# The last projection with tokens in partitions: residual transposed into PSUM, products of 256 columns added on it, norm and output by token tile

**Profiler page.** How to read it: one execution, slowest core, us unless ns; L and a number is a source line. 1 busy time by engine, 2 the same in 40 slices (tenths; PEclk the granted TensorE clock), 3 DMA queues, 4 the chain that set the end, 5 groups by cost and what they waited for, 6 DMA issues and landing times.

```text
span 1245.8 us, 16589 instructions
## 1 busy us (share of the span) xinstructions
PE 1214.3 (97%) x5568; PEld 986.4 (79%) x5568; DVE 629.5 (51%) x854; ACT 486.7 (39%) x715; POOL 553.1 (44%) x311
## 2 busy tenths in 40 slices
PE   7899899999999999999999999999999999999997
PEld 5677678888888888888877887788888888888876
DVE  6589855432134413466387422266677136622654
ACT  5234634533222222244465432344455234322344
POOL 4393123444444344455423545654355444443441
PEclk9899999999999999999999999999999999999999
DMA  6732113332433333234320223434233333333211
GB/s 189 148 90 87 35 36 100 101 88 80 119 97 90 100 102 93 72 89 118 102 68 27 78 82 101 118 102 118 77 92 105 100 100 88 98 102 102 84 51 68
DMA packets 219505, 115.14 MB, mean 92 GB/s; under 512 B 4195, under 2 KB 217921, under 8 KB 219457
## 3 DMA queue, kind: packets, MB, share of 16 engines
q1 hardware_dynamic: 219441, 114.50, 31.9%
q10 hardware_dynamic: 16, 0.00, 0.0%
HBM read 112.39 MB, written 2.10 MB: 92 GB/s over the span
## 4 chain that ended last, share of the span: by engine, by line
issue 43%; PE 28%; POOL 20%; DVE 4%; ACT 2%; DMA 1%; POOLq 1%; SPq 0%; DVEq 0%; ACTq 0%
PE ps L1170 27%; POOL w_lo L466 19%; DVE sq_sum L790 1%; ACT w_hi L546 1%; DVE mid L1016 1%; DMA w_stage<-in_w_in 1%; DVE mid L783 1%; POOL mid L459 1%; DVE mid L1026 1%; ACT mid L681 0%; DVE h_lo L795 0%; ACT g_hi L686 0%; SPq L373 0%; ACT mid L678 0%; DVE rs L805 0%
## 5 line engine op out<-in xcount | busy, mean ns | idle before, releaser
L466 POOL TENSOR_TENSOR w_lo<-w_stage,w_hi 128x1024 fp32r<-128x1024 f32 x218 | 535.0, 2464 | 666.3 <-ACT w_hi L546 666.2
L1170 PE MATMUL ps<-h_hi,w_hi 128*128 128x512 f32 x1104 | 438.5, 397 | 1.8 <-POOL w_lo L466 1.1
L1170 PE MATMUL ps<-h_hi,w_lo 128*128 128x512 f32 x1104 | 431.3, 391 | 0.0
L1170 PE MATMUL ps<-h_lo,w_hi 128*128 128x512 f32 x1104 | 430.9, 390 | 0.0
L546 ACT ACTIVATE w_hi<-w_stage 128x1024 fp32r<-128x1024 f32 x218 | 227.0, 1056 | 367.9 <-PE ps L1170 364.1
L1170 PEld LDWEIGHTS ps<-h_hi,w_hi 128*128 128x128 f32 x1104 | 208.1, 188 | 51.2 <-issue 7.3
L1170 PEld LDWEIGHTS ps<-h_lo,w_hi 128*128 128x128 f32 x1104 | 208.2, 189 | 44.4 <-issue 2.2
L1170 PEld LDWEIGHTS ps<-h_hi,w_lo 128*128 128x128 f32 x1104 | 207.9, 188 | 44.0
L1170 PE MATMUL ps<-g_hi,w_hi 128*128 128x512 f32 x544 | 212.0, 390 | 2.0 <-DVE g_lo L1028 1.9
L1170 PE MATMUL ps<-g_lo,w_hi 128*128 128x512 f32 x544 | 211.7, 389 | 0.0
L1170 PE MATMUL ps<-g_hi,w_lo 128*128 128x512 f32 x544 | 211.6, 389 | 0.0
(11 more groups left out here) (141 smaller groups left out, 686.2 us busy)
## 6 DMA issues: line engine op xcount, KB each, us to landing
w_stage<-in_w_up SPq DMA_DIRECT2D x66, 512.0 KB, 3.8
w_stage<-in_w_in SPq DMA_DIRECT2D x50, 512.0 KB, 3.9
w_stage<-in_w_down SPq DMA_DIRECT2D x32, 512.0 KB, 3.6
w_stage<-in_w_gate SPq DMA_DIRECT2D x22, 512.0 KB, 3.8
w_stage<-in_w_out SPq DMA_DIRECT2D x16, 512.0 KB, 3.5
w_stage<-in_w_down SPq DMA_DIRECT2D x16, 384.0 KB, 3.1
mid<-in_x SPq DMA_DIRECT2D x8, 256.0 KB, 6.3
w_stage<-in_w_attn_branch SPq DMA_DIRECT2D x8, 256.0 KB, 2.7
```

Of the source, the lines that this page charges most:

```text
L466: pool.tensor_tensor(w_lo[:, s, c], w_stage[:, s, c], low_of(w_hi[:, s, c]), ALU.subtract).then_inc(w_lo_ready, 1)
L1170: ins = pe.matmul(bank(par if banks is None else banks, m), a, b, start=first and i == 0, stop=last and i == 2)
```

**Timings so far.**

| | us |
|---|---|
| time, median of 3 runs | 1248.16 (1247.87 to 1249.33) |
| the profiled execution's own time | 1247.56 |
| its span | 1245.8 |
| TensorE products busy | 1214.3 (97%) |
| TensorE weight loads busy | 986.4 (79%) |
| VectorE busy | 629.5 (51%) |
| ScalarE busy | 486.7 (39%) |
| GpSimd busy | 553.1 (44%) |

**Task.**

```python
def rms_norm_2(x, g):
    xf = x.astype(jnp.float32)
    y = xf * lax.rsqrt(jnp.mean(xf * xf, axis=-1, keepdims=True) + NORM_EPS)
    return (y * g.astype(jnp.float32)).astype(x.dtype)

def second_block(x, ..., w_down, final_norm):
    h = x
    for l in range(DEPTH):
        ...
        h = h + jnp.einsum("bsd,de->bse", merged, w_out[l])
        hn = rms_norm_2(h, ffn_norm[l])
        up = causal_depthwise_conv(jnp.einsum("bsd,df->bsf", hn, w_up[l]), ffn_conv_w[l])
        gate, val = jnp.split(up, 2, axis=-1)
        h = h + jnp.einsum("bsf,fd->bsd", jax.nn.silu(gate) * val, w_down[l])
    return rms_norm_2(h, final_norm)
```

**Change tried.** The down projection of the last hidden group (6 chunks) is computed with tokens in partitions. The residual is transposed into all eight PSUM banks (four token tiles, two halves of 512 features), and the products, with the hidden activations' 128x128 block held and 256 weight columns moving, are accumulated on top. There are 4 panels x 4 tiles x 6 chunks x 3 = 288 products of 256 columns where there were 144 of 512. ScalarE squares each finished bank with an accumulated sum; the gain is a row loaded into all partitions; VectorE multiplies the first half by the gain while the second half's products run; the root, the reciprocal and the second half's scaling are done for each tile, and each tile's halves leave as two transfers of 256 KB.

```diff
@@ -119,7 +121,7 @@
 
         for name, a in (("norm1", norm1_g[0]), ("norm2", norm2_g[0]), ("mix", mix_norm_2[0]),
-                        ("ffn", ffn_norm_2[0]), ("final", final_norm_2), ("b_in", b_in_2[0]),
+                        ("ffn", ffn_norm_2[0]), ("b_in", b_in_2[0]),
                         ("pool", pool_scale[0])):
             vector_rows(name, 0, a.rearrange("(r c) -> r c", c=P))
         vector_rows("conv", 0, conv_w_2[0].rearrange("t (r c) -> (t r) c", c=P))
@@ -171,7 +173,7 @@
         merged = mid[:, 0:4096]
         branch = mid[:, 4096:5120].rearrange("p (b s) -> p b s", b=2)
         gates = mid[:, 5120:6144].rearrange("p (b s) -> p b s", b=2)
-        yT = mid[:, 0:4096]
+        gain_row = mid[:, 0:D]
         y_out = mid[:, 4096:8192].rearrange("p (t d) -> p t d", t=NT)
         f_in = mid[:, 8400:8400 + 4 * CZ].rearrange("p (b s) -> p b s", b=4)
         f_cv = mid[:, 10464:10464 + 4 * T].rearrange("p (b s) -> p b s", b=4)
@@ -331,7 +338,15 @@
             return 2 * (u // 4) + u % 2, ((0, 1), (2, 3))[u // 2 % 2]
 
         assert (PANELS - 1) % 2 == 0
-        Y_BANKS = (2, 4, 6, 0)
+        LAST = PANELS - D // 256
+
+
+
+        def y_bank(t, half):
+            return ps[:, 4 * (1 - half) + t, :]
+
+        def y_half(half):
+            return slice(512 * half, 512 * half + 512)
 
         def inner(ap):
@@ -445,12 +460,16 @@
                 load_branches(MIX2 + 2 * i, MIX2 % 2, i * P)
                 load_gates(MIX2 + 2 * i + 1, (MIX2 + 1) % 2, i * P)
             load_pairs(OUT2, D // 256, w_out_2[0], 0)
+            sp.wait_ge(merged_ready, KC)
+            sp.dma_start(gain_row[:, :], bass.AP(final_norm_2.tensor, final_norm_2.offset, [[0, P], [1, D]]))\
+              .then_inc(gain_landed, 16)
             load_ffn(FFN2, w_up_2[0], w_up_2[0], F, w_down_2[0])
             for t in range(NT):
-                sp.wait_ge(y_vec, t + 1)
-                sp.wait_ge(y_act, t + 1)
-                sp.dma_start(out[0, t * P:(t + 1) * P, :], y_out[:, t, :]).then_inc(out_landed, 16)
-            sp.wait_ge(out_landed, 16 * NT)
+                for half, done in enumerate((y_act, y_vec)):
+                    sp.wait_ge(done, t + 1)
+                    sp.dma_start(out[0, t * P:(t + 1) * P, y_half(half)], y_out[:, t, y_half(half)])\
+                      .then_inc(out_landed, 16)
+            sp.wait_ge(out_landed, 16 * 2 * NT)
 
         @block.gpsimd
@@ -536,11 +555,12 @@
                 act.wait_ge(signal, value)
                 act.sem_inc(waits_passed, 1)
 
-            def high_part(n, s, m):
-
+            def high_part(n, s, m, read=None):
 
                 act.wait_ge(w_landed[s][m], 8 * n - 8 * s + 16)
-                if not static(n) or n >= 2:
+                if read is not None:
+                    act.wait_ge(mm_done, 2 * read + m + 1)
+                elif not static(n) or n >= 2:
                     act.wait_ge(mm_done, 2 * n + m - 3)
                 c = slice(m * HALF, (m + 1) * HALF)
                 act.activation(w_hi[:, s, c], w_stage[:, s, c], ACT.Copy).then_inc(w_hi_ready, 1)
@@ -648,16 +668,9 @@
                         n = n0 + 2 * i + j
                         for e in range(2):
                             m = 4 * i + 2 * j + e
-                            if gain != "final":
-                                ahead(n, (n0 + j) % 2, [e])
+                            ahead(n, (n0 + j) % 2, [e])
                             wait_apart(evacuated, 2 * n + e + 1)
-                            if gain == "final":
-                                act.activation(chunk(yT, m), chunk(xT, m), ACT.Copy, scale=col(gain, m))\
-                                   .then_inc(y_scaled, 1)
-                                wait_apart(sq_added, KC * r + m - 1)
-                                act.activation(sq[:, e, :], chunk(xT, m), ACT.Square).then_inc(x_squared, 1)
-                            else:
-                                norm_chunk(r, m, e, gain)
+                            norm_chunk(r, m, e, gain)
 
             def ffn(base, r, second):
                 done = FC if second else 0
@@ -690,10 +703,6 @@
                                 ahead(nd + 2 * i + j, (nd + j) % 2)
                     elif not second:
                         update_norm(nd, 2, "mix")
-                    else:
-                        ahead(nd, nd % 2)
-                        ahead(nd + 1, (nd + 1) % 2)
-                        update_norm(nd, 4, "final")
 
             update_norm(OUT1, 1, "norm2")
             ffn(FFN1, 1, False)
@@ -765,13 +774,30 @@
 
             update_norm(OUT2, 3, "ffn")
             ffn(FFN2, 3, True)
-            act.wait_ge(norm_summed, 5)
-            act.activation(rms_col[:, :], ps[:, 0, 0:NT], ACT.Sqrt, scale=1.0 / D, bias=eps[:, 1:2])\
-               .then_inc(norm_rooted, 1)
-            act.wait_ge(rs_ready, 5)
+
+            act.activation(rms_col[:, 0:1], eps[:, 1:2], ACT.Sqrt)
+
+            def y_squares(half, t):
+                act.wait_ge(y_part[half], t + 1)
+                act.activation(y_out[:, t, y_half(half)], y_bank(t, half), ACT.Square, scale=float(D) ** -0.5,
+                               accum_out=y_sq[:, half, t:t + 1]).then_inc(y_squared[half], 1)
+
+            ahead(LAST, LAST % 2)
+            for t in range(NT - 1):
+                y_squares(0, t)
+            act.wait_ge(y_part[0], NT)
+            for m in range(2):
+                high_part(LAST + 3, (LAST + 1) % 2, m, LAST)
+            y_squares(0, NT - 1)
             for t in range(NT):
-                act.wait_ge(y_turned, t + 1)
-                act.activation(y_out[:, t, 0:512], ps[:, Y_BANKS[t], :], ACT.Copy, scale=rs_col[:, t:t + 1])\
+                y_squares(1, t)
+                act.wait_ge(y_squared[1], t + 1)
+                act.wait_ge(y_biased, t + 1)
+                act.activation(rms_col[:, t:t + 1], y_sq[:, 1, t:t + 1], ACT.Sqrt,
+                               bias=y_bias[:, t:t + 1]).then_inc(y_rooted, 1)
+                act.wait_ge(y_gained, t + 1)
+                act.wait_ge(y_inverted, t + 1)
+                act.activation(y_out[:, t, y_half(0)], y_out[:, t, y_half(0)], ACT.Copy, scale=rs_col[:, t:t + 1])\
                    .then_inc(y_act, 1)
 
 
@@ -986,10 +1012,7 @@
                             update(n, e, n0 + j, 4 * i + 2 * j + e)
                         for e in range(2):
                             dve.wait_ge(evacuated, 2 * n + e + 1)
-                            if gain == "final":
-                                add_squares(r, 4 * i + 2 * j + e, sq[:, e, :])
-                            else:
-                                norm_low(r, 4 * i + 2 * j + e, e, gain)
+                            norm_low(r, 4 * i + 2 * j + e, e, gain)
 
             def ffn(base, r, second):
                 done = FC if second else 0
@@ -1032,8 +1055,8 @@
                             for j in range(2):
                                 for e in range(2):
                                     update(nd + 2 * i + j, e, nd + j, 4 * i + 2 * j + e)
-                    else:
-                        update_norm(nd, 4 if second else 2, "final" if second else "mix")
+                    elif not second:
+                        update_norm(nd, 2, "mix")
 
             update_norm(OUT1, 1, "norm2")
             ffn(FFN1, 1, False)
@@ -1149,13 +1172,19 @@
             dve.memset(f_in[:, :, 0:2], 0.0).then_inc(pads_cleared, 1)
             dve.wait_ge(pads_cleared, 3)
             ffn(FFN2, 3, True)
-            dve.wait_ge(norm_rooted, 5)
-            dve.reciprocal(rs_col[:, :], rms_col[:, :]).then_inc(rs_ready, 1)
-            dve.wait_ge(rs_ready, 5)
+            dve.wait_ge(gain_landed, 16)
             for t in range(NT):
-                dve.wait_ge(y_turned, t + 1)
-                dve.tensor_scalar(y_out[:, t, 512:1024], ps[:, Y_BANKS[t] + 1, :], rs_col[:, t:t + 1], None,
-                                  ALU.mult).then_inc(y_vec, 1)
+                dve.wait_ge(y_squared[0], t + 1)
+                dve.tensor_scalar(y_bias[:, t:t + 1], y_sq[:, 0, t:t + 1], eps[:, 1:2], None,
+                                  ALU.add).then_inc(y_biased, 1)
+                dve.tensor_tensor(y_out[:, t, y_half(0)], y_bank(t, 0), gain_row[:, y_half(0)],
+                                  ALU.mult).then_inc(y_gained, 1)
+            for t in range(NT):
+                dve.wait_ge(y_rooted, t + 1)
+                dve.reciprocal(rs_col[:, t:t + 1], rms_col[:, t:t + 1]).then_inc(y_inverted, 1)
+                dve.wait_ge(y_inverted, t + 1)
+                dve.scalar_tensor_tensor(y_out[:, t, y_half(1)], y_bank(t, 1), rs_col[:, t:t + 1],
+                                         gain_row[:, y_half(1)], ALU.mult, ALU.mult).then_inc(y_vec, 1)
 
         @block.tensor
@@ -1380,6 +1409,8 @@
                         norm_sum(r)
                         panel(n0 + 1, n0 + 1, H)
                     panels(n0, nf // 2, H, first=0 if gi else 1)
+                    if nd == LAST:
```

(65 more changed lines are left out.)

**Outcome.** Change in run time: -0.34%.

| | before | after |
|---|---|---|
| median of 15 runs each, us | 1248.13 (1245.65 to 1250.33) | 1243.65 (1241.41 to 1249.09) |
| profiled execution's own time, us | 1247.56 | 1241.41 |
| its span, us | 1245.8 | 1239.6 |
| granted clock of TensorE over the span | 0.992 | 0.997 |

The ratio of after to before is 0.9966, with a 95% interval of 0.9956 to 0.9976: the kernel became 0.34% faster, 4.2 us.

What follows compares the result with a forecast made beforehand. TensorE was taken as the bound up to the last projection, then a serial 12.6 us chain. TensorE's end at 1235.3, plus 2.4 and 3.3 us, gave near 1241, 4.8 us earlier, shaded to 4.4: 1243.8 us, range 1241.4 to 1247.6.

Steps and rivals of the forecast that it cites:

- TensorE ends about 2 us later: Last projection: TensorE's last product was put at about 1235.3 us, 2 us later than before.
- the mis-sized term: Last projection: each product of 256 columns was taken at 0.115 us, against 0.228 us for 512.
- The transposes of the residual: Start of the last projection: 32 transposes cost 3.6 us, starting at 1198.35 us.
- the weight load still hides behind 256 columns: Last projection: each product's own weight load adds nothing beyond the assumed pitch of 0.115 us.
- The strongest way to the other side: Last projection: load not hidden, pitch 0.14 us, 288 products 7 us more, kernel 1251 us; slower side's chance 0.11.
- the transposes swallow the wait for the last chunk: Last projection: transposes and 60 products on five chunks run to 1208.9 us, covering the wait of about 1.9 us.
- behind the last product 2.4 us to the last scaling, then 3.3 us: Kernel's end: square, root, reciprocal, scaling and handovers take 2.4 us, to 1237.7; the last 512 KB of output 3.3 us.
- The end of the projection: TensorE's last product, put at about 1235.3 us after 228 products taking 26.2 us.
- the tail: Behind the last product: 2.4 us of norm to 1237.7 us, then 3.3 us of output.
- the shade: Whole kernel: the gain of 4.8 us from the terms was lowered to 4.4 us.
- The reason given for the gain: Kernel's end: norm and output of three token tiles hide behind the fourth's products.

**Why the prediction held, and which terms were off.**

**The main cause.** The kernel became 4.2 us faster (ratio 0.9966, 0.9956 to 0.9976) because the output now leaves by token tile, beside TensorE's products, in place of 2 MB at once behind the last one. With all output transfers held until the last tile was scaled, and nothing else altered, the kernel took 1248.73 us against 1250.15 us for the kernel before in the same session, ratio 1.0006 (0.9989 to 1.0023). The traces show the same without the differences that arise upstream: from the last up block to the end 47.35 us with the hold, 43.18 without it, 47.45 in the kernel before.

**The balance of the rest.** The projection got 3.17 us longer up to its last product (38.03 us after the last up block, 34.86 before). From the last product to the first possible output it got 3.53 us shorter (5.60 before, 2.07 with the output held). The output itself, 2 MB, takes about 7.0 us from first issue to the end before, and 7.26 with the hold. 3.17 - 3.53 + 0.27 is -0.1 us: the turned projection and the shorter chain pay for each other, and what is left is the early output. It needs the order by tile: with the four tiles finished together in the last panel the kernel took 1250.73 us, ratio 1.0016 (1.0001 to 1.0031), since the last of four rounds of square, root and scaling on ScalarE, 1.92 us apart, then ended 7.0 us behind the start of the last product.

**Predicted: TensorE ends about 2 us later.** The direction was right, the size too small: 3.17 us. The prediction took 0.115 us for a product of 256 columns, about half of the 0.228 us that it took for one of 512 (the chain it read gives 26.20 / 114 = 0.230, the steady distance between starts is 0.227). Measured was 0.120 us, so 288 x 0.005 = 1.4 us more. This is the mis-sized term. Half the columns are not half the time, because each product has a fixed piece: 512 columns at 0.227 us and 256 at 0.120 differ by 0.107 us for 256 columns, one column per cycle at 2.4 GHz, which leaves 0.013 us apart from the columns, and the change doubles the number of products. The transposes of the residual were close: 3.6 us taken for 32, measured 3.49. The prediction's own terms add up to 1235.1 us for TensorE's end and not to the 1235.3 that it wrote; these 0.2 us have no source, and they made the miss look smaller.

**Predicted: the weight load still hides behind 256 columns.** The distance of 0.120 us fits that, by a narrow margin. With the columns of each product cut from 256 to 128 the distance stayed at 0.112 us, where the columns and the fixed piece would ask for 0.067. So 0.112 us is the floor for a product with a new weight block, and 0.120 lies just above it. The strongest way to the other side, 0.14 us and a kernel of 1251 us, did not come about. The Trainium skill, "TensorE: Matmul & The Clock Gate", section "LDWEIGHTS (loading the stationary operand)", gives a load of 128 columns as 128 / 1.2, about 107 ns; the trace's 112 ns agrees with it within 5 ns.

**Predicted: the transposes swallow the wait for the last chunk.** Right. In the kernel before, TensorE waited 1.9 us for that chunk. With the residual's transposes left out of the changed kernel, the stage was 1.66 us shorter and not 3.49, and TensorE waited 0.8 us for banks and 0.5 us for the chunk; with them it did not wait at all.

**Predicted: behind the last product 2.4 us to the last scaling, then 3.3 us.** Measured 2.05 and 3.10 us, together 5.15 where it was 12.6 before. The square with the read of its sum took 0.70 us (0.75 predicted), the root 0.30 (0.27), the reciprocal 0.17 (0.19), the scaling 0.72 (0.7 to 1.1), and the handovers together 0.16. The Trainium skill, "DMA: Bandwidth & Descriptors", section "Anatomy of one DMA — SWDGE (gpsimd) path", fits a transfer that GpSimd issues as 2.0 us plus its bytes at 436 GB/s; by that fit an estimate for one of these transfers of 256 KB is 2.6 us. Here SyncE issues them, the trace's median from issue to landing is 2.2 us, and no run here has the other path.

**The sum.** The prediction had 4.8 us from its terms, shaded it to 4.4 without giving a reason, and gave 1243.8 us; measured are 1243.65 us at the median, 4.2 us by the ratio and 4.27 us from the traces. The end of the projection was put 1.1 us too early, and the tail was over-priced by 0.55 us; the shade took up most of the rest. That the number came out within 0.2 us is thus in part luck. The reason given for the gain, that norm and output of three tiles hide, was right; how much of it hangs on the output was not seen. The prediction put 1.7 us of the gain on the output (5.0 to 3.3) because it read only the stretch behind the last scaling; counted that way 1.9 us were measured, but holding the output back cost 4.2. Before the change, the first transfer left 1.95 us ahead of the end of the last scaling, so the output's real length on the path was 7.0 us.

**What to carry to other kernels.**

Count an output from its first issue to the end, not from the last arithmetic: here the count from the last arithmetic says 5.0 us and that from the first issue 7.0, and it was the longer one that leaving by tile shortened. An orientation that finishes rows of the output one after another can pay for itself even where its products are less efficient, if the work behind one tile (here about 2.0 us of ScalarE) fits within the products of the next (2.16 us). When a matmul is cut to narrower products, price them with a fixed piece and with the floor that a new weight block brings, each read from rows of that width, and not by the ratio of the widths.

**What the runs showed of the hardware.**

With a new 128x128 weight block for each, float32r products start 0.227 us apart at 512 columns, 0.120 at 256 and 0.112 at 128, all at a granted clock of 1.00 (2.4 GHz). Between 256 and 128 columns almost nothing is gained. The line through the first two (13.3 ns and 0.417 ns a column) meets the floor of 112 ns near (112 - 13.3) / 0.417 = 237 columns, an estimate from these three distances; no run here has a width near it.

Five profiles with the same code ahead of the last up block, that of the changed kernel and those of the four experiments, differ by up to 7.6 us in when they reach it (1196.42 to 1203.98 us). Their granted clock in stretches of 31 us up to 186 us lay between 0.81 and 1.00. A gain of 4 us in the last 50 us of such a kernel is read better from a mark near the change than from the span.
